# Dilated q and k, memory's q and gates of a transformer kernel: seven products per pair of tiles

### What is the reference?

```python
h = _rms_norm(x, g_pre_mix)
proj = h @ w_in
y_mla = _mla(proj[..., :OFF_Q], proj[..., OFF_Q:OFF_KV], proj[..., OFF_KV:OFF_KR], positions, ...)
y_dil = _dilated_mixture(proj[..., OFF_KR:OFF_DIL])      # q, k, v: 3 groups of 4 heads of 128
y_mem = _mem_attention(proj[..., OFF_DIL:OFF_MEMQ], mem, g_mem, w_mem_kv)   # 4 heads of 128
gates = jax.nn.sigmoid((proj[..., OFF_MEMQ:] + b_gate).astype(jnp.float32)).astype(x.dtype)
gates = gates.reshape(B, S, N_BRANCH, D_MODEL)
merged = (gates[:, :, 0] * (y_mla @ w_br_mla)
          + gates[:, :, 1] * (y_dil @ w_br_dil)
          + gates[:, :, 2] * (y_mem @ w_br_mem))
x = x + _rms_norm(merged @ w_o, g_post_mix)
h2 = _rms_norm(x, g_pre_ffn)
x = x + _rms_norm(_conv_ffn(h2, w_ffn_up, conv_w, conv_b, w_ffn_down), g_post_ffn)
```

### What does the change do?

For a pair of output tiles the weights are cut in two halves of input features and two tiles (`a_`, `b_`), and `h` in two halves of features and two of tokens. Seven products, each four matmuls of 256 columns, give the four quarters of the output. GpSimd makes the sums of weights for each pair (`pair_sums`) and, once, those of `h` (`hn_t`). P1, P6, P7 and P4 are added into one and the same bank `a`; ScalarE copies the bank's sum to its place after P1, P6 and P7 (`snap1` to `snap3`), and TensorE adds the next product when that copy is done. VectorE adds P2, P5 and P3 from the banks `b` and `c`. The sums of weights take the place of ring slot 2 while the dilated projections run, whose slabs then alternate between slots 0 and 1.

```diff
         gs, tp = [take(512) for _ in range(2)], take(512)
+        S_gate = take(2048)
+        T_hn = arena[:, WORDS - 4096:WORDS]
+        assert top[0] <= WORDS - 4096, top[0]
+        S_dil = [ring[2][:, 0:2048], ring[2][:, 2048:4096]]
         top[0] = mark_f
...
         for g in range(3):
-            load("dil_q", g, ("dil_q_pe", g, 3), D["w_dil"][g])
-            load("dil_k", g, ("dil_k_pe", g, 3), D["w_dil"][3 + g])
+            load("dil_q", g, ("dil_q_pe", g, 1, "P4"), D["w_dil"][g])
+            load("dil_k", g, ("dil_k_pe", g, 1, "P4"), D["w_dil"][3 + g])
             load("dil_v", g, ("dil_v_pe", g, 3), D["w_dil"][6 + g])
-        load("memq", 0, ("memq_pe", 3), D["w_memq"])
+        load("memq", 0, ("memq_pe", 0, 1, "P4"), D["w_memq"])
         load("memkv", 0, ("memk_pe", 3), D["w_memkv"][0])
...
             for half in range(2):
-                load("gate", 2 * br + half, ("branch_pe", br, 4 * half + 3), D["w_gate"][2 * br + half])
+                load("gate", 2 * br + half, ("gate_pe", br, 2 * half + 1, "P4"), D["w_gate"][2 * br + half])
         for n in range(2):
...
+        SLOT_OF["w_ukv", 0] = 0
+        for g in range(3):
+            for n, name in enumerate(("dil_q", "dil_k", "dil_v")):
+                SLOT_OF[name, g] = (3 * g + n + 1) % 2
+        assert [SLOT_OF[x] for x in (("w_cq", 0), ("w_uq", 0), ("memq", 0), ("memkv", 0), ("memkv", 1))] == [2, 1, 0, 1, 2]
         at_load = {x[:2]: i for i, x in enumerate(LOADS)}
...
+        SEVEN = ("P1", "P2", "P6", "P5", "P7", "P3", "P4")
         def dilated(g):
-            for what in ("dil_q", "dil_k", "dil_v"):
-                for n in range(4):
-                    for part in range(4):
-                        yield what, g, n, part
+            for what in ("dil_q", "dil_k"):
+                for p in range(2):
+                    for name in SEVEN:
+                        yield what, g, p, name
+            for n in range(4):
+                for part in range(4):
+                    yield "dil_v", g, n, part
+        def tile_halves(tag, i, p):
+            w = slab(tag, 2 * i + p // 2 if tag == "gate" else i).rearrange("p (i k x c) -> p i k x c", i=2, k=4, x=4)
+            return w[:, :, :, 2 * (p % 2)], w[:, :, :, 2 * (p % 2) + 1]
+        def landed_slab(tag, i, p):
+            return here(tag, 2 * i + p // 2 if tag == "gate" else i)
+        def seven_sums(tag, i, p):
+            x = S_gate if tag == "gate" else S_dil[p % 2]
+            return [quarter(x, n) for n in range(4)]
+        def seven_banks(tag, i, p):
+            if tag == "gate":
+                return (4, 6, 5) if p % 2 == 0 else (6, 4, 5)
+            x, y, z = (1, 3, 5) if tag != "memq" and i == 0 else (0, 1, 2)
+            return (x, y, z) if p % 2 == 0 else (y, x, z)
+        def half_of(x, g, t):
+            if g == 0:
+                return x[:, 256 * t:256 * t + 256]
+            if g == 1:
+                return grouped(x, 1)[:, :, 64 * t:64 * t + 64]
+            return grouped(x, 2)[:, :, :, 16 * t:16 * t + 16]
+        def seven_out(tag, i, p):
+            if tag == "gate":
+                tiles, g = gs, 0
+            else:
+                x, g = (qe, 0) if tag == "memq" else (qkv[i][("dil_q", "dil_k").index(tag)], i)
+                tiles = [x[:, n * 512:(n + 1) * 512] for n in (2 * p, 2 * p + 1)]
+            return {10 * (m + 1) + t + 1: half_of(x, g, t) for m, x in enumerate(tiles) for t in range(2)}
+        def seven_in(tag, i, b):
+            x, g = ps[:, b, 0:256], 0 if tag in ("memq", "gate") else i
+            return natural(x, g) if g else x
...
         def memory():
-            q = [("memq", n, part) for n in range(4) for part in range(4)]
-            yield from (*q[:8], ("mem_norm",), *q[8:])
+            q = [("memq", 0, p, name) for p in range(2) for name in SEVEN]
+            yield from (*q[:7], ("mem_norm",), *q[7:])
             for n in range(4):
...
         def branch(br):
-            for n in range(8):
-                yield "gate", br, n
-                yield "branch", br, n
+            for p in range(4):
+                for name in SEVEN:
+                    yield "gate", br, p, name
+                yield "branch", br, 2 * p
+                yield "branch", br, 2 * p + 1
...
-        mixture = [s for h in MIX for s in [("mix_in", h), early[4 * h], *(x for g in range(3) for x in (
-            ("mix", h, g), early[4 * h + 1 + g])), ("mix_out", h)]]
-        after_mix = [*mixture, *lane_order(4, early[16:]), *branch(2)]
+        mixture = [s for h in MIX for s in [("mix_in", h), *early[9 * h:9 * h + 2], *(x for g in range(3) for x in (
+            ("mix", h, g), *early[9 * h + 2 + 2 * g:9 * h + 4 + 2 * g])), ("mix_out", h), early[9 * h + 8]]]
+        after_mix = [*mixture, *lane_order(4, early[36:]), *branch(2)]
...
                     e.wait_ge(*at("dn_out_pe", 7))
+                if (name, n) == ("memkv", 1):
+                    e.wait_ge(*at("memq_pe", 0, 1, "P3"))
                 a = 0
...
+            def seventh(tag, i, p, name):
+                (a, b, c), (a_, b_) = seven_banks(tag, i, p), tile_halves(tag, i, p)
+                s, t = seven_sums(tag, i, p), [quarter(T_hn, n) for n in range(4)]
+                bank, left, right, n, first, event = {
+                    "P1": (a, a_[:, 0], H[:, 0, :, 0], None, True, "snap1"),
+                    "P2": (c, a_[:, 1], H[:, 1, :, 0], None, True, "c11"),
+                    "P6": (a, s[1], t[1], 1, False, "snap2"),
+                    "P5": (b, s[0], t[0], 0, True, "c22"),
+                    "P7": (a, s[2], t[2], 2, False, "snap3"),
+                    "P3": (c, s[3], H[:, 1, :, 1], 3, True, "c12"),
+                    "P4": (a, b_[:, 1], t[3], None, False, "c21")}[name]
+                if name == "P1":
+                    e.wait_ge(*landed_slab(tag, i, p))
+                if n is not None:
+                    e.wait_ge(*at("hn_t", n))
+                    e.wait_ge(*at(f"{tag}_s", i, p, n))
+                take_banks(bank)
+                for k in range(4):
+                    m = e.matmul(ps[:, bank, 0:256], left[:, k], right[:, k], start=first and k == 0, stop=k == 3,
+                                 skip_group_check=not first)
+                m.then_inc(*mark(f"{tag}_pe", i, p, name))
+                leave_banks((f"{tag}_{event}", i, p), bank)
             def project_dilated(what, g, n, part):
+                if what != "dil_v":
+                    seventh(what, g, n, part)
+                    return
                 b, w = bank_of(g, n), slab(what, g)
...
                     e.wait_ge(*here(what, g))
-                    if what == "dil_v" and g == 2:
+                    if g == 2:
                         e.wait_ge(*at("hp", 7))
...
                 for k in range(2 * part, 2 * part + 2):
-                    if what != "dil_v":
-                        m = e.matmul(ps[:, b, :], w[:, (4 * k + n) * 128:(4 * k + n) * 128 + 128], hk(k),
-                                     start=k == 0, stop=k == 7)
-                    else:
-                        hv = hp[:, k * 512 + n * 128:k * 512 + n * 128 + 128] if g == 2 else natural(hk(k), g)[:, n]
-                        m = e.matmul(ps[:, b, :], hv, w[:, k * 512:(k + 1) * 512], start=k == 0, stop=k == 7)
+                    hv = hp[:, k * 512 + n * 128:k * 512 + n * 128 + 128] if g == 2 else natural(hk(k), g)[:, n]
+                    m = e.matmul(ps[:, b, :], hv, w[:, k * 512:(k + 1) * 512], start=k == 0, stop=k == 7)
                 if part == 3:
...
-            def gate(br, n):
-                b, w = 4 + 2 * (n % 2), slab("gate", 2 * br + n // 4)
-                x = n % 4
-                e.wait_ge(*here("gate", 2 * br + n // 4))
-                take_banks(b)
-                for k in range(8):
-                    m = e.matmul(ps[:, b, :], w[:, k * 512 + x * 128:k * 512 + x * 128 + 128], hk(k), start=k == 0, stop=k == 7)
-                m.then_inc(*mark("gate_pe", br, n))
-                leave_banks(("gate_ev", br, n), b)
             def branch_(br, n):
-                b, w = 5 + 2 * (n % 2), slab("br", br)
+                b, w = 7 - 2 * (n % 2), slab("br", br)
                 y, a = (y_mla, y_dil, y_mem)[br], n // 4 * 2048 + n % 4 * 128
...
+            def snaps(tag, i, p, name):
+                if name not in ("P1", "P6", "P7", "P4"):
+                    return
+                a, out = seven_banks(tag, i, p)[0], seven_out(tag, i, p)
+                e.wait_ge(*at(f"{tag}_pe", i, p, name))
+                place_, event = {"P1": (11, "snap1"), "P6": (12, "snap2"), "P7": (22, "snap3"), "P4": (21, "c21")}[name]
+                copy(out[place_], seven_in(tag, i, a)).then_inc(*mark(f"{tag}_{event}", i, p))
             def project_dilated(what, g, n, part):
-                if part < 3:
-                    return
-                b = bank_of(g, n)
-                x = qkv[g][("dil_q", "dil_k", "dil_v").index(what)][:, n * 512:(n + 1) * 512]
```

(128 more changed lines are left out.)

### What did one profiled run look like?

The page is one execution under the profiler, slowest core; times in us unless marked ns, Lnnn a source line. Parts: engine busy times, 40 slices in busy tenths (PEclk is TensorE's granted clock), DMA queues, the critical chain, the costliest instruction groups (busy, mean ns, idle before and its releaser), DMA issues.

```text
span 2965.9 us, 37931 instructions
## 1 busy us (share of the span) xinstructions
PE 2841.7 (96%) x15682; PEld 1854.4 (63%) x15682; DVE 1397.0 (47%) x2876; ACT 979.1 (33%) x2471; POOL 103.6 (3%) x64
## 2 busy tenths in 40 slices
PE   8899999999999999999999989999999999999998
PEld 3677778777777867654644334455454444588886
DVE  3457575756657555632343423422244311677733
ACT  1436446453644543012333223221224311212200
POOL 0000000000000010000000000001000000000031
PEclk9999999999999999999999999999999999999999
DMA  5101111110111142321000022111122111221220
GB/s 221 46 10 54 55 22 44 22 47 20 49 60 22 72 169 98 136 85 64 29 29 22 33 71 77 39 75 57 71 85 85 43 71 57 85 86 60 100 111 29
DMA packets 76332, 193.63 MB, mean 65 GB/s; under 512 B 56096, under 2 KB 60960, under 8 KB 64512
## 3 DMA queue, kind: packets, MB, share of 16 engines
q1 hardware_dynamic: 52720, 181.92, 16.4%
q10 hardware_dynamic: 23440, 9.28, 1.2%
HBM read 181.22 MB, written 9.96 MB: 64 GB/s over the span
## 4 chain that ended last, share of the span: by engine, by line
PE 90%; ACT 5%; DVE 3%; DMA 1%; issue 1%; SPq 0%; DVEq 0%; ACTq 0%
PE ps L1853 9%; PE ps L1129 7%; PE ps L1186 7%; PE ps L1224 6%; PE ps L1785 6%; PE ps L1651 5%; PE ps L1408 5%; PE ps L1881 4%; PE ps L1187 4%; PE ps L1655 3%; PE ps L1796 3%; ACT arena L1910 2%; PE ps L1539 2%; PE ps L1267 2%; PE ps L1277 2%; PE ps L1238 2%
## 5 line engine op out<-in xcount | busy, mean ns | idle before, releaser
L1910 ACT ACTIVATE arena<-ps 64x64 f32<-64x64 f32 (+8 forms) x947 | 308.3, 355 | 672.6 <-PE ps L1224 88.2
L1186 PE MATMUL ps<-arena 128*128 128x512 f32 x512 | 263.4, 595 | 1.7 <-DVE arena L2547 1.7
L1853 PE MATMUL ps<-arena 128*128 128x256 f32 x1176 | 254.5, 378 | 0.0
L1853 PEld LDWEIGHTS ps<-arena 128*128 128x128 f32 x1176 | 222.2, 189 | 32.6 <-issue 0.5
L1129 PE MATMUL ps<-arena 128*128 128x512 f32 x496 | 220.8, 604 | 14.7 <-DVE arena L2903 5.1
L1911 ACT ACTIVATE arena<-ps,arena 128x128 f32<-128x128 f32 x544 | 156.3, 381 | 85.9 <-PE ps L1342 45.8
L1129 PEld LDWEIGHTS ps<-arena 128*128 128x128 f32 x496 | 95.2, 193 | 138.6 <-issue 130.1
L1224 PE MATMUL ps<-arena 128*128 128x256 f32 x768 | 178.0, 385 | 0.0
L1651 PE MATMUL ps<-arena 128*128 128x512 f32 x384 | 173.0, 593 | 2.3 <-ACT arena L1910 2.1
L1187 PEld LDWEIGHTS ps<-arena 128*128 128x128 f32 x512 | 96.8, 189 | 124.3 <-issue 124.3
L1408 PE MATMUL ps<-arena 128*128 128x512 f32 (+1 forms) x512 | 171.7, 491 | 0.0
(11 more groups left out here) (341 smaller groups left out, 4183.0 us busy)
## 6 DMA issues: line engine op xcount, KB each, us to landing
arena<-in_ada_w SPq DMA_DIRECT2D x12, 2048.0 KB, 9.2
arena<-in_w_up SPq DMA_DIRECT2D x11, 2048.0 KB, 7.6
arena<-in_w_dil SPq DMA_DIRECT2D x9, 2048.0 KB, 7.6
arena<-in_w_dn SPq DMA_DIRECT2D x8, 2048.0 KB, 10.2
arena<-in_w_gate SPq DMA_DIRECT2D x6, 2048.0 KB, 7.7
arena<-in_w_down SPq DMA_DIRECT2D x4, 2816.0 KB, 9.4
arena<-in_att_in SPq DMA_DIRECT2D x5, 2048.0 KB, 7.5
arena<-in_w_z SPq DMA_DIRECT2D x8, 1024.0 KB, 4.8
```

Source lines behind the costliest of these rows:

```text
L1186: e.matmul(ps[:, b1, :], w, uT[:, k * T_ALL + 256:(k + 1) * T_ALL], start=k == 0, stop=k == 7)
L1853: m = e.matmul(ps[:, b, 0:256], left[:, k], right[:, k], start=k == 0, stop=k == 3)
L1910: return e.activation(out, x, ACT.Copy)
```

### What were the times without the change?

| | before |
|---|---|
| median of 3 runs | 2964.95 us (2962.61 to 2965.96) |
| span of the profiled execution | 2965.9 us |
| TensorE busy, whole span | 2841.7 us (96%) |
| VectorE, ScalarE, GpSimd busy | 1397.0, 979.1, 103.6 us |
| 1792 to 1880 us (MLA attention): TensorE, VectorE, ScalarE, GpSimd busy | 86.31, 36.63, 25.32, 0.00 us of 88.00 |
| 1880 to 2200 us (dilated attention, memory's projections) | 311.53, 96.94, 72.53, 8.12 us of 320.00 |
| 2200 to 2390 us (mixture, memory's attention) | 184.18, 74.63, 78.20, 0.00 us of 190.00 |
| 2390 to 2480 us (third branch) | 88.49, 11.77, 6.78, 0.00 us of 90.00 |
| granted clock of TensorE in these four | 1.00, 1.00, 0.99, 1.00 of full speed |

### What was expected?

The prediction took TensorE as the limit from 1792 to about 2471 us; a gain of 22.5 us less 6 for hand-overs and 2 for the late slab, near 14.5 us, gave 2950.5 us, range 2941 to 2963.

### Did it help?

New time over old: 0.9879, so faster.

The changed kernel takes 2928.8 us (median of 4 runs, 2928.47 to 2933.09) against 2964.84 us before: 36.0 us less, a ratio of 0.9879 with a 95% interval of 0.9865 to 0.9893. The forecast was 2950.5 us, with 2941 at the least; the way was right, the size too small.

What follows compares the result with a forecast made beforehand.

Steps and rivals of the forecast that it cites:

- What the change is worth: TensorE's matmuls for 26 pairs: 6.9 us a pair before, 6.06 after, 0.87 gained each, 22.5 us in all.
- The limit: From 1792 to about 2471 us TensorE is the limit, busy 86.31 of 88.00 us in MLA; other engines mostly idle.
- The hand-overs: TensorE waiting on ScalarE's copies of the shared bank, 78 times: 6 us, mostly when copies queue behind an exp.
- slow case: Attention stages: each copy comes behind a whole softmax step; 78 waits of 0.4 us, 31 us, outweigh the gain: 2974 us.
- GpSimd's sums: Some 1.2 us each, 5 us a pair, ahead of TensorE except at the start of MLA.
- late slab at the start of MLA: At the start of MLA the slab lands later, so GpSimd's sums are not ahead of TensorE: 2 us.
- the prediction's costs: What is taken off the gain: 6 us for the 78 hand-overs and 2 us at the start of MLA.

### Why was the prediction right in its way and wrong in its size?

**What the change is worth.** The prediction priced a pair of tiles at 6.9 us before and 6.06 us after, 0.87 us gained, and 22.5 us for the 26 pairs. (The two prices differ by 0.84 us; 0.87 is one of the seven products at its price. The slip is worth 0.7 us.) That is the step that failed, by a factor of two. It took the 16 records of 7.04 us in the timeline for the 16 matmuls of a pair, and divided the up projection's busy time by 1176 records as if they were matmuls. A float32 matmul is two records here: 192 gate matmuls gave 384 records, 728 matmuls of the seven products give 1456. A product costs 1.73 us and not 0.87, a pair of gates went from 13.8 us in the timeline (2 x 6.88) to 12.1, and the work taken away is 26 x 4 x 0.433 = 45 us, where 0.433 us is one float32 matmul of 256 columns, twice 254.5 / 1176. The busy time of the changed lines says the same: 173.0 + 29.2 + 170.8 = 373.0 us before, 327.6 us after, 45.4 less. This is the main cause of the measured 36.0 us, and it was tested: with one product of each pair issued a second time, and nothing else touched, the kernel took 2971.3 us, 40 to 43 us more, and the gain over the kernel before (2966.4 us beside it) was gone.

**The limit.** That TensorE bounds these stages, so that work taken from it comes out of the time, was right: TensorE's busy time fell by 41.6 us and the span of the profiled execution by 39.2 us, of which 36.5 us lie behind the first MLA scores.

**The hand-overs.** The prediction gave 6 us to the 78 waits of TensorE for ScalarE's copies out of the shared bank, and its slow case 31 us. They cost 2.0 us, in 6 waits, and the same projections had waited 3.3 us for ScalarE to empty their banks before (2.1 for the dilated q and k, 1.2 for memory's q). The same factor is at work: a copy of 0.39 us has 1.73 us of another product to hide under, not 0.87, and is done 1.1 us early. Behind a softmax step, too, it is rarely late: for 72 of the 78 copies the trace shows no wait.

**GpSimd's sums.** Their size was about right, 1.34 us for each against 1.2 forecast, and TensorE did not wait for one of them. The 2 us put on a late slab at the start of MLA did not show either. What the prediction had no term for is that the sums slow VectorE: a two-input addition within SBUF beside them went from 685 to 1045 ns in the mean, and the scaling of the softmax weights from 288 to 332 ns in the mean, with 1581 ns at the longest (623 before). With the sums left out these durations were those of before and the attention stages 2.8 us shorter.

**Where the other 9 us went.** Of 45.1 us, 36.0 came out. In the attention stages 14 pairs should give 24.3 us and gave 19.9, 4.4 less; TensorE's idle time there grew from 11.8 to 15.5 us. About 2.8 of the 4.4 us go with GpSimd's sums: with them left out the stages were that much shorter and the idle time was 13.0 us. The rest fits softmax waits that less work of TensorE no longer covers. Its waits on the scaled weights grew from 1.7 to 8.5 us there; they were still 6.6 without the sums, and 6.0 with the sums kept and one product of each pair issued twice. From the mixture to the last branch 12 pairs should give 20.8 us and gave 19.0; of the missing 1.8 us the granted clock has about 1.4, an estimate: TensorE was busy for 6.1 us at half clock there, and for 3.4 us before. After the branches 2.4 us more were lost to the clock. That makes 8.6 us. Only the sums' share was isolated by a run of its own, and that in one profile; the division of the rest is read from one profile of each kernel, and differences of 1 us in it are no more than that.

So the prediction's costs, 8 us, were near the 9 us given back, but by luck: by this division two fifths of these 9 us are the clock and most of the others waits for VectorE, and it had a term for neither. With the right price of a pair its own sum would have been 45 - 6 - 2 = 37 us. Its gain was half of the real one.

### What carries over to other kernels?

Before a row's time is divided by its count, hold the count against the loops of the code: the unit of a record is not always the instruction that one wrote, and a price per tile taken between two landmarks in the timeline (from one line's first matmul to the next line's first) does not depend on it. Seven products for eight paid 36 of 45 us here, where TensorE is the limit and each product (1.73 us) is long against the copy that must follow it (0.39 us); the chain of products through one bank cost 2.0 us, with another product between two of the chain. Sums on GpSimd made TensorE wait for none of them, but they lengthened some of VectorE's operations within SBUF, so look for a latency chain there. And work taken from the limiting engine uncovers waits that it had hidden: subtract for them.

### What did the runs show of the hardware?

- A float32 matmul of 512 columns takes two records of 0.43 us each at a granted clock of 1.00 (2.4 GHz; 6.88 us for 16), and one of 256 columns two of 0.216 us (254.5 us for 1176): halving the columns halves the cost, with nothing lost. The Trainium skill, "FP8 and Floating Point Precision", section "TensorE Precision Notes", says that true FP32 takes four passes through the array; an estimate from this with one column per cycle, as "TensorE: Matmul & The Clock Gate", section "Step-by-step: what each phase is for", has it, is 4 x 512 / 2.4 GHz = 0.853 us. The trace agrees with 0.86 us.
- GpSimd's two-input sums lengthen some of VectorE's operations and not others, in the mean of each group: additions of two SBUF tensors (685 to 1045 ns) and scalings within SBUF (288 to 332 ns, to 429 ns with twice the sums), but not operations that read PSUM (292 and 288 ns) and not reductions within SBUF (286 ns for 128 columns in all of these runs). The Trainium skill, "GPSIMD Engine Reference", section "1. Specifications", states that the SBUF interfaces are shared with VectorE, with contention for VectorE's instructions in a 2-port mode or with two SBUF inputs. The traces agree for the additions. The scalings have one tensor as input and run faster than reductions (488 against 686 ns for 512 columns before); whether they are in such a mode no run here shows. One operation of 48 elements beside the first gate's sums took 1.05 us instead of 0.21.
- TensorE's clock fell in a stage that the change does not touch. Windows of 7 us around the wait for the norm, from 57 us behind the last branch on: length, busy us (records), granted clock, DMA share and GB/s, first of the kernel before.

```profile
2528.00:2535.00 7.00, 2.84 (x7) 1.00 0.79 295
2535.00:2542.00 7.00, 6.94 (x12) 0.76 0.71 304
2542.00:2549.00 7.00, 4.62 (x11) 1.00 0.00 0
```

The same of the changed kernel:

```profile
2486.40:2493.40 7.00, 2.85 (x7) 0.89 0.80 290
2493.40:2500.40 7.00, 7.00 (x11) 0.62 0.72 309
2500.40:2507.40 7.00, 4.68 (x8) 0.87 0.00 0
2507.40:2514.40 7.00, 7.00 (x16) 0.89 0.01 2
```

  TensorE idles 4.2 us there in both. In the changed kernel the granted clock goes to 0.62 of a window, most of it at 1.2 GHz, and comes back later. All four profiles with the new gates took 91.5 us from the last branch to the up projection's first product of 256 columns, the two with the old ones 89.1 and 89.6. Why the gates' form reaches so far was not tried; it stays open.
